# Expert gate and up weights loaded and released in halves of four channel stripes

### What does this kernel compute?

```python
def hybrid(x):
    h = x + token_mixer(rmsnorm(x, norm1_g), ...)      # four mixers, gates, w_out
    hn = rmsnorm(h, norm2_g)
    h = h + hierarchical_moe(hn, ...)
    return rmsnorm(h, final_g)

# in hierarchical_moe, for the rows xb of each expert e:
#   (silu(xb @ w1[e]) * (xb @ w3[e])) @ w2[e]          # w1 gate, w3 up, w2 down
# the results are weighted by the router and summed per token
```

### Which lines change?

Every gate or up load behind the first 18 becomes two DMAs, one per half of its 8 KiB per partition (stripes k 0 to 3, stripes k 4 to 7). TensorE waits for the first halves at k = 0 and for the second halves at k = 4, and signals `hid_half` after k = 3. SyncE reloads the first half of a gate or up place at `hid_half`, the second at `hid_ps`. In each group the order of issue is now: first halves of all gates and ups, then second halves of all of them, then the downs. The 18 arrival semaphores become two sets of nine, one per pair of places and half.

```diff
-        exp_in = [ctx.enter_context(nc.semaphore(f"exp_in{i}")) for i in range(RING)]
+        first_in = [ctx.enter_context(nc.semaphore(f"first_in{i}")) for i in range(RING // 2)]
+        second_in = [ctx.enter_context(nc.semaphore(f"second_in{i}")) for i in range(RING // 2)]
...
+        def arrivals(i, second=False):
+
+            uses = [LOADS[u][1] for u in range(i % RING // 2 * 2, i + 1, RING)]
+            return 32 * sum(kind < 2 or not second for kind in uses)
...
+            def load_half(i, h, expert):
+
+                words = slice(h * SLOT // 2, (h + 1) * SLOT // 2)
+                sp.dma_start(ring_slot(i % RING)[:, words], (e_gate, e_up)[LOADS[i][1]][expert][:, words])\
+                    .then_inc((first_in, second_in)[h][i % RING // 2], 16)
+
+            def load_down(i, expert):
+                sp.dma_start(ring_slot(i % RING), e_down[expert]).then_inc(first_in[i % RING // 2], 16)
+
             def load_expert(i, expert):
-
-                sp.dma_start(ring_slot(i % RING), (e_gate, e_up, e_down)[LOADS[i][1]][expert]).then_inc(exp_in[i % RING], 16)
+                if LOADS[i][1] == 2:
+                    load_down(i, expert)
+                else:
+                    load_half(i, 0, expert)
+                    load_half(i, 1, expert)
...
-            def freed(i):
+            def freed(i, h):
 
                 _, kind, g = LOADS[i - RING]
-                if kind < 2:
+                if kind == 2:
+                    sp.wait_ge(s.y_ps, 2 * g + 2)
+                elif h == 0:
+                    sp.wait_ge(s.hid_half, g + 1)
+                else:
                     sp.wait_ge(s.hid_ps, g + 1)
-                else:
-                    sp.wait_ge(s.y_ps, 2 * g + 2)
-
-            for i in range(RING, LOAD_OF[STATIC, 0]):
-                freed(i)
-                load_expert(i, LOADS[i][0])
-            sp.wait_ge(s.order_ready, 1)
+
             expert = {}
-            for i in range(LOAD_OF[STATIC, 0], len(LOADS)):
-                position, kind, _ = LOADS[i]
-                if kind == 0:
-                    expert[position] = sp.value_load(LIST[0:1, position:position + 1], min_val=0, max_val=NE - 1)
-                freed(i)
-                load_expert(i, expert[position])
+            for g in range(GROUPS):
+                mine = [i for i in range(RING, len(LOADS)) if LOADS[i][2] == g]
+                for h in range(2):
+                    for i in mine:
+                        position, kind, _ = LOADS[i]
+                        if i == LOAD_OF[STATIC, 0] and h == 0:
+                            sp.wait_ge(s.order_ready, 1)
+                        if position < STATIC:
+                            expert[position] = position
+                        elif kind == 0 and h == 0:
+                            expert[position] = sp.value_load(LIST[0:1, position:position + 1], min_val=0, max_val=NE - 1)
+                        if kind < 2:
+                            freed(i, h)
+                            load_half(i, h, expert[position])
+                        elif h == 1:
+                            freed(i, 1)
+                            load_down(i, expert[position])
...
-            def arrived(position, kind):
-
-                i = LOAD_OF[position, kind]
-                pe.wait_ge(exp_in[i % RING], 16 * (i // RING + 1))
+            def arrived(n, pair, kind, second=False):
+
+                for position, _, _ in tiles(n, pair)[::2 if kind == 2 else 1]:
+                    i = LOAD_OF[position, kind]
+                    pe.wait_ge((second_in if second else first_in)[i % RING // 2], arrivals(i, second))
 
             def hidden(n, pair):
 
                 after(pe, s.hid_ready, n * 2 - 1 + pair)
-                for position, _, _ in tiles(n, pair):
-                    arrived(position, 0)
-                    arrived(position, 1)
                 for k in range(KD):
+                    if k % (KD // 2) == 0:
+                        arrived(n, pair, 0, k > 0)
                     if pair == 0 and k % 2 == 0:
                         pe.wait_ge(s.xe_ready, n * 8 + k + 2)
                     for position, at, width in tiles(n, pair):
                         x = xe[:, k, pair * P + at:pair * P + at + width]
                         ins = mm(bank[pair][at:at + width, :], x, wide(LOAD_OF[position, 0] % RING // 2, k),
                                  start=(k == 0), stop=(k == KD - 1), skip_group_check=True)
+                    if k == KD // 2 - 1:
+                        ins.then_inc(s.hid_half, 1)
                 ins.then_inc(s.hid_ps, 1)
...
-                    for position, _, _ in tiles(n, pair):
-                        arrived(position, 2)
+                    arrived(n, pair, 2)
```

More of the change, by code:

```diff
@@ L153, in trunk_kernel @@
             rank_ps total_ps counts_sb sel_ready gather_ps xe_ready order_ready over_ready
-            wselt_ps selt_sb hid_ps hid_t hid_ready hidt_ps hidt_sb y_ps y_hi y_split o_ps o_free
+            wselt_ps selt_sb hid_half hid_ps hid_t hid_ready hidt_ps hidt_sb y_ps y_hi y_split o_ps o_free
             final_sq final_root out_ready stored router_chain sel_part sel_chain step_chain x_chain order_chain wsel_part
@@ L412, in trunk_kernel @@
         LOAD_OF = {(position, kind): i for i, (position, kind, _) in enumerate(LOADS)}
-        def ring_loads(r):
-            return len(range(r, len(LOADS), RING))
+        def arrivals(i, second=False):
+            uses = [LOADS[u][1] for u in range(i % RING // 2 * 2, i + 1, RING)]
+            return 32 * sum(kind < 2 or not second for kind in uses)
+        LAST_USE = {pair: max(range(2 * pair, len(LOADS), RING)) for pair in range(3)}
         def wide(pair, k):
@@ L544, in _ @@
                         for kind, slot in ((0, 2 * u), (1, 2 * u + 1), (2, 4 + u)):
-                            sp.dma_start(ring_slot(slot), (e_gate, e_up, e_down)[kind][e]).then_inc(exp_in[slot], 16)
+                            sp.dma_start(ring_slot(slot), (e_gate, e_up, e_down)[kind][e])\
+                                .then_inc(first_in[slot // 2], 16)
             sp.end_ifs()
@@ L766, in _ @@
             act.wait_ge(s.over_ready, 1)
-            position, kind, _ = LOADS[LATE]
-            act.dma_start(ring_slot(LATE), (e_gate, e_up, e_down)[kind][position]).then_inc(exp_in[LATE], 16)
+            act.dma_start(ring_slot(LATE), e_down[LOADS[LATE][0]]).then_inc(first_in[LATE // 2], 16)
             for n in range(1, STEPS):
@@ L1717, in over_hidden @@
                 pe.wait_ge(s.hid_ready, n * 2 - 1 + pair)
-                for slot in (2 * pair, 2 * pair + 1):
-                    pe.wait_ge(exp_in[slot], j * 16 + 16 * (ring_loads(slot) + 1))
+                pe.wait_ge(first_in[pair], j * 32 + arrivals(LAST_USE[pair]) + 32)
                 for k in range(KD):
@@ L1755, in over_down @@
                     pe.wait_ge(s.hidt_sb, n * 2 + pair + 1)
-                    pe.wait_ge(exp_in[4 + pair], j * 16 + 16 * (ring_loads(4 + pair) + 1))
+                    pe.wait_ge(first_in[2], j * 32 + arrivals(LAST_USE[2]) + 32)
                 pe.wait_ge(s.y_split, n * 4 + (half + 1 if pair else half - 1))
```

### What does the profiler show before the change?

The page is one execution under the profiler, slowest core; times in us unless marked ns, Lnnn a source line. Parts: engine busy times, 40 slices in busy tenths (PEclk is TensorE's granted clock), DMA queues, the critical chain, the costliest instruction groups (busy, mean ns, idle before and its releaser), DMA issues.

```text
span 505.7 us, 7323 instructions
## 1 busy us (share of the span) xinstructions
PE 440.9 (87%) x2851; PEld 314.1 (62%) x2851; DVE 289.5 (57%) x593; ACT 153.4 (30%) x274; POOL 5.7 (1%) x15
## 2 busy tenths in 40 slices
PE   3999999999999999999948995999999999259183
PEld 3998988879999999998844343354443544114021
DVE  3688658767888547556389676444636446104014
ACT  6573446434544354454330110110111110100003
POOL 3100000000000000000000000000000000000000
PEclk9999999999999999999969998899999999759698
DMA  8885257677636368751970999789999999999942
GB/s 296 235 257 167 84 188 253 225 271 250 229 106 204 110 197 292 261 168 12 353 312 16 426 420 417 280 354 397 364 399 413 414 395 424 421 422 421 423 202 86
DMA packets 53590, 141.13 MB, mean 279 GB/s; under 512 B 8395, under 2 KB 39346, under 8 KB 41266
## 3 DMA queue, kind: packets, MB, share of 16 engines
q1 hardware_dynamic: 53122, 139.52, 73.3%
q10 hardware_dynamic: 432, 1.12, 0.6%
HBM read 139.58 MB, written 1.05 MB: 278 GB/s over the span
## 4 chain that ended last, share of the span: by engine, by line
PE 75%; DMA 12%; DVE 8%; issue 2%; ACT 2%; SPq 0%; DVEq 0%; ACTq 0%
PE bank L1711 15%; PE bank L1406 9%; PE bank L1407 9%; PE bank L1408 9%; PE bank L1748 7%; DMA expert_slots<-in_w_exp_up 6%; PE bank L1612 5%; DMA scratch<-in_w_exp_up 4%; PE bank L1680 2%; PE bank L1681 2%; PE bank L1773 2%; PE bank L1465 2%; DMA expert_slots<-in_w_in 1%; PE bank L1392 1%; PE bank L1774 1%
## 5 line engine op out<-in xcount | busy, mean ns | idle before, releaser
L1406 PE MATMUL bank<-act_hi,w_parts 128*128 128x256 f32 x384 | 111.9, 291 | 1.6 <-DVE act_lo L815 1.1
L1711 PE MATMUL bank<-expert_slots,merged_t 128*64 128x512 f32 (+1 forms) x336 | 89.3, 633 | 25.4 <-DMA scratch<-in_w_exp_up 15.1
L1408 PE MATMUL bank<-act_lo,w_parts 128*128 128x256 f32 x384 | 107.9, 281 | 0.0
L1407 PE MATMUL bank<-act_hi,w_parts 128*128 128x256 f32 x384 | 107.8, 281 | 0.0
L808 DVE TENSOR_TENSOR w_parts<-expert_slots,w_parts 128x1024 fp32r<-128x1024 f32 (+4 forms) x63 | 72.0, 1170 | 17.6 <-ACT w_parts L598 17.6
L1406 PEld LDWEIGHTS bank<-act_hi,w_parts 128*128 128x128 f32 x384 | 72.8, 190 | 3.9 <-DVE w_parts L808 2.1
L1407 PEld LDWEIGHTS bank<-act_hi,w_parts 128*128 128x128 f32 x384 | 72.4, 189 | 0.6 <-issue 0.2
L1408 PEld LDWEIGHTS bank<-act_lo,w_parts 128*128 128x128 f32 x384 | 72.4, 189 | 0.0
L598 ACT ACTIVATE w_parts<-expert_slots 128x1024 fp32r<-128x1024 f32 (+4 forms) x63 | 62.0, 1021 | 24.2 <-issue 11.3
L1711 PEld LDWEIGHTS bank<-expert_slots,merged_t 128*64 128x64 f32 (+1 forms) x336 | 26.7, 130 | 66.5 <-issue 66.4
L1711 PE MATMUL bank<-scratch,merged_t 128*32 128x512 f32 (+1 forms) x112 | 54.0, 639 | 1.1 <-DMA expert_slots<-in_w_exp_up 1.1
(11 more groups left out here) (266 smaller groups left out, 670.8 us busy)
## 6 DMA issues: line engine op xcount, KB each, us to landing
expert_slots<-in_w_exp_down SPq DMA_DIRECT2D x24, 1024.0 KB, 11.0
expert_slots<-in_w_exp_gate SPq DMA_DIRECT2D x21, 1024.0 KB, 9.2
expert_slots<-in_w_exp_up SPq DMA_DIRECT2D x21, 1024.0 KB, 11.3
expert_slots<-in_w_gate SPq DMA_DIRECT2D x16, 1024.0 KB, 5.7
expert_slots<-in_w_in SPq DMA_DIRECT2D x8, 1024.0 KB, 5.9
scratch<-in_w_exp_gate SPq DMA_DIRECT2D x7, 1024.0 KB, 7.5
scratch<-in_w_exp_up SPq DMA_DIRECT2D x7, 1024.0 KB, 9.5
scratch<-in_w_exp_down SPq DMA_DIRECT2D x5, 1024.0 KB, 6.8
```

Source lines behind the costliest of these rows:

```text
L1406: mm(dst, wh, xh, start=first, stop=False)
L1407: mm(dst, wl, xh, start=False, stop=False)
L1408: return mm(dst, wh, xl, start=False, stop=last)
L1711: ins = mm(bank[pair][at:at + width, :], x, wide(LOAD_OF[position, 0] % RING // 2, k), start=(k == 0), stop=(k == KD - 1), skip_group_chec ...
```

### How fast was the old version?

| | before |
|---|---|
| median of 3 runs | 508.88 us (507.55 to 509.7) |
| profiled execution | 507.51 us, span 505.7 us |
| PE busy | 440.9 us, 87% |
| DVE / ACT busy | 289.5 us / 153.4 us |
| DMA | 141.13 MB, mean 279 GB/s |
| DMA rate in the slices from 430 to 480 us | 421 to 424 GB/s |
| expert weights | 96 loads of 1024 KB |

### What was expected?

From about 390 us the experts were taken as bound by weight DMA. Stream lateness of 4.5 us, less 1.7 us at the end, plus 1.2 us for the clock, gave +4 us: 512.9 us, range 506 to 518.

### Faster or slower?

Slower: a run takes 1.3% more time than it did.

The changed kernel takes 516.16 us (median of 10 runs, 514.41 to 517.29) against 509.42 us before (10 runs, 507.55 to 510.73): ratio 1.0132, 95% interval 1.0114 to 1.015. It is slower, clear of the interval, though by less than 2%. The profiled execution has a span of 513.9 us, 8.2 us longer.

What follows compares the result with a forecast made beforehand.

Steps and rivals of the forecast that it cites:

- The blocked queue: In group 8, first halves issue at about 357.7, 369.3 and 372.5 us; free second halves wait behind them, emptying the queue.
- The price of it: Weight stream 4.5 us late: 6 us empty queue against 0.8, about 1 in group 9, some 2 given back.
- Smaller packets: Packets of the halved gate and up loads: given no price, said only to be able to add time.
- The slack at the end: Last hidden product's piece shrinks from 8.86 to 4.4 us; downs land near 488 us, so only 1.7 us is gained.
- The clock: TensorE idles before the last downs and may run them and the scatter at a lower clock: 1 to 2 us more.
- The other side: Backlog hides the blocked order; the 3.4 us lead and 1.7 us shorter tail both count: 504 us; faster given 0.17.
- A reading: At the end of the four-expert groups, the last hidden product was said to wait 18.9 us for an up matrix.

### Why was the prediction right in its cause and low in its sizes?

The main cause of the slowdown is the order in which SyncE issues the halves in the first two groups of four experts. All first halves stand ahead of all second halves, and SyncE issues in order; the last first halves must wait for TensorE, and behind them wait second halves whose places have long been free. With only that order undone the kernel took 507.35 us, ratio 0.9965 to the kernel before, where the change has 516.16 us and 1.0132.

- **The blocked queue.** Predicted: first halves of the first group of four (group 8) at about 357.7, 369.3 and 372.5 us, second halves only behind them, an empty queue in between. Right: they went out at 358.80, 370.41 and 373.84 (the whole trace is about 1.1 us later at this stage), the next ones at 374.84, and the DMA share fell to 0.31 from 366 to 372 us.
- **The price of it.** Predicted: the stream of weights 4.5 us late (6 us of empty queue against 0.8 before, 1 us more in the second group of four, 2 us given back by the earlier first halves; these parts add up to 4.2). This is the term that was mis-sized: the last down matrix landed at 494.8 us against 487.8, 7.0 us late. The empty stretch was not too small in the prediction: 3.9 us of bytes are missing from 366 to 372 us. Left out was the slow loading around the holds: the changed kernel loads at 332 and 370 GB/s from 372 to 390 us and at 336 from 410 to 420, at a DMA share near 1. With the order undone these are 387, 414 and 419, with the same sizes of load. From 350 to 430 us the kernel before moved 32.23 MB and the changed one 29.13. Halves alone, nothing held back, moved 32.05; whole loads held back in the changed order moved 31.23, cost only 3.5 us and ran at 426 GB/s behind the gap. By these profiled executions, one of each kernel, hold and halves together lose more (3.10 MB) than the two apart (0.18 and 1.00). Why was not settled.
- **Smaller packets.** The prediction gave them no price. Right where nothing is held back: loads split in two in the old order and with the old waits took 509.95 us, ratio 0.9991, at 415 instead of 422 GB/s with a full queue. Behind a hold it was not right, as the bytes above show. The Trainium skill, "DMA: Bandwidth & Descriptors", section "Bandwidth", advises DMAs of 1 MiB or more for at least 75% of peak. Here, with many in the queue at once, DMAs of 512 KB kept 98% of the rate of the 1 MiB ones; no run here has one alone.
- **The slack at the end.** Predicted: the last down matrix lands near 488 us in the kernel before, shortly ahead of the down product at 489.28, so the shorter piece behind the last arrival gives back only 1.7 us (these two times give 1.3). Right: it landed at 487.8, and the product waited 1.5 us longer for its other operand. In the changed kernel the product starts 0.2 us behind the landing. So 1.2 us came back, and 7.0 us late became 5.8 for the down product.
- **The clock.** Predicted: 1 to 2 us more, since TensorE waits ahead of the downs. Measured: in the changed kernel the granted clock falls from 1.00 (490 to 493 us) to 0.57 (493 to 496) in that wait, and the last down product takes 6.20 us, at 0.50, against 3.64 us at 1.00 before: 2.6 us more, above the predicted 1 to 2. In the four profiled kernels that cut the last hidden product in halves it takes 5.17 to 6.54 us; in the four that run it in one piece, 3.64 us three times and 5.34 once, so one piece alone does not make sure of the full clock. With the last hidden product alone put back in one piece it took 3.64 us, but started 3 us later, and the kernel took 516.06 us. So halving that product shows no gain: what it gains in start, the down product loses at the lower clock level, 1.2 GHz. The Trainium skill, "TensorE: Matmul & The Clock Gate", section "Part 1: The HAM clock gate (the "warmup" mystery)", says that the default state is the throttled one and that activity releases it; the two windows agree.
- **The other side.** The prediction's way to a faster kernel was that earlier arrivals and a backlog would make the order harmless. The backlog was not there. What is left of the idea is small: with the order undone, halves released early are worth 0.35% (0.01% to 0.69%). In that kernel the last down matrix landed at 485.9 us, 1.9 us earlier than before: about the 2 us that the prediction gave to the earlier release.
- **A reading.** The prediction says that the last hidden product waits 18.9 us for an up matrix. That is the time of this load from issue to landing; TensorE waited 10.29 us for it. The sum does not use the number.

The sum: predicted 4 us, measured 6.7 us between the medians. The late stream was 7.0 us and not 4.5, the shorter last piece gave back 1.2 and not 1.7, and the clock added 2.6 and not 1.2. That gives 8.3 us, about the 8.2 by which the two profiled executions differ; the medians differ by 6.7, so each term may be somewhat smaller in the other runs.

### What carries over to other kernels?

A queue that issues in order holds back all that stands behind a wait, free or not. When loads are cut into pieces with different release times, list for each piece what frees its place, and issue in the order of those times, above all where the ring wraps over groups of another size; here that order was worth 1.7% and the early release itself about 0.3%, barely clear of the noise. Ahead of the last product, look at what its other operand waits for before making it shorter: here a piece that ended early let the engine wait, and the product behind it ran at the low clock. And take the end of a stream from the landing of its last load, not from the falling DMA share.

### What did the runs show of the hardware?

- DMA share 1 does not mean full rate. Behind a hold, a burst of 512 KB loads ran at 332 to 370 GB/s at a share of 0.97 to 1.00, where the same loads without the hold ran at 387 to 419 in the same windows. Loads of 1024 KB behind a like hold ran at 426 GB/s. A hold is not needed for a slow stretch: the split loads in the old order ran at 375 GB/s from 390 to 400 us (share 0.99), and with group 8 put right they ran at 351 from 366 to 372 (share 1.02). The cause is open.
- The DMA share falls ahead of the end of a stream: in the kernel before it was 0.43 from 484 to 487 us, and the last matrix landed at 487.8.
- Undoing one of two holds does not give half of the gain: with group 8 put right the empty stretch moved to 396 to 408 us (shares 0.43 and 0.82), since the backlog that had hidden group 9's hold was gone.
